# Latent attention of a two-layer trunk in two halves of four heads, with negated scores and an earlier difference of output weights

### What is the reference?

```python
for l in range(DEPTH):
    u = rms_norm(h, norm_mix[l])
    ...
    o_a = hgrn2_mixer(q_a, f_a, i_a, g_a, lbs[l], hgrn_norm[l])
    o_b = short_conv_mixer(b_b, c_b, h_b, conv_w[l], conv_norm[l])
    o_c = mla_mixer(c_q, c_kv, k_pe, cos, sin, mla_q_norm[l], mla_w_uq[l],
                    mla_kv_norm[l], mla_w_ukv[l], mla_out_norm[l])
    mixed = jnp.concatenate([o_a.astype(u.dtype), o_b.astype(u.dtype), o_c.astype(u.dtype)], axis=-1)
    h = h + mixed @ w_out[l]
    h = h + cross_attention(rms_norm(h, norm_cross[l]), rms_norm(mem, norm_mem[l]),
                            xa_wq[l], xa_wk[l], xa_wv[l], xa_wo[l])
    h = h + hier_moe(rms_norm(h, norm_ffn[l]), ...)

def mla_mixer(c_q, c_kv, k_pe, cos, sin, q_norm, w_uq, kv_norm, w_ukv, out_norm):
    q = (rms_norm(c_q, q_norm) @ w_uq).reshape(B_, S_, MLA_HEADS, MLA_NOPE + MLA_ROPE)
    ...
        s = (jnp.einsum('bqhd,bkhd->bhqk', qn, k_nope)
             + jnp.einsum('bqhr,bkr->bhqk', qp, k_rot)).astype(jnp.float32) * scale
        ...
        s = jnp.where(mask, s, MASK_VALUE)
        p = jax.nn.softmax(s, axis=-1).astype(v.dtype)
        return jnp.einsum('bhqk,bkhv->bqhv', p, v)
    ...
    return group_rms_norm(o, out_norm, MLA_HEADS)
```

### What was edited?

The latent attention is split into two halves of four heads. The first half's scores follow the third query job, the second half's follow the values; each half has its own reductions, exponentials, divisions, turned probabilities and outputs. The keys are negated where they are copied, and the scale goes into the norm of the latent queries, so that the reductions are minima whose results are the bias of the exponential as they stand; the cross attention does the same. The wait for the output weight and VectorE's first difference of it (proj_t1) stand ahead of the first query job's rotation. Product op7 moves from before the turned probabilities to after the second half's outputs, in two parts with parts of xv3 and the second sum of squares between. The scales, masks, buffers and counts that follow from this are left out of the diff, and so is the list of jobs with their banks.

```diff
@@ -1233,6 +1236,9 @@
                         mm = channel_tile(o[:, k * S:(k + 1) * S], wq, (2 * n + k) * QROWS, QROWS, lat, chunks=2)
                     mm.then_inc(pe_job, 1)
                 latent_queries(0)
+                for n in range(2):
+                    wait_unit(base, f"out{n}")
+                pe.sem_inc(M["half_done"], 1)
                 block_sums("convss", tb("blk64"), cu, "conv_sq", 1)
                 latent_queries(1)
                 pe.wait_ge(M["state_ready"], in_layer(lay, "state_ready", 1))
@@ -1244,11 +1250,6 @@
                             mm = pe.matmul(o[head, pair * S + ch * CHUNK:pair * S + (ch + 1) * CHUNK], head_states[head, ch - 1, pair],
                                            ql[head, pair, ch * CHUNK:(ch + 1) * CHUNK], start=True, stop=True, tile_position=(HD * odd, HD * odd))
                 mm.then_inc(pe_job, 1)
-                latent_queries(2)
-                for n in range(2):
-                    wait_unit(base, f"out{n}")
-                pe.sem_inc(M["half_done"], 1)
-                latent_queries(3)

                 wait_unit(base, "ukv")
                 pe.wait_ge(M["lat_ready"], in_layer(lay, "lat_ready", 2))
@@ -1258,26 +1259,32 @@
                         hx = (4 * n + 2 * k) * NOPE
                         mm = pe.matmul(o[:, k * S:(k + 1) * S], wkv[:, hx:hx + 2 * NOPE], lat[:, 2], start=True, stop=True)
                     mm.then_inc(pe_job, 1)
+                latent_queries(2)
+
+                def latent_scores(half):
+
+                    pe.wait_ge(M["mla_k"], in_layer(lay, "mla_k", half + 2))
+                    pe.wait_ge(M["mla_q"], in_layer(lay, "mla_q", half + 1))
+                    for n in MLA_SCORES[half]:
+                        o = begin(f"ms{n}")
+                        if n < 4:
+                            for k in range(2):
+                                mm = pe.matmul(o[:, k * S:(k + 1) * S], mqT[:, 2 * n + k, P:S], mkT[:, 2 * n + k], start=True, stop=True)
+                        else:
+                            for k in range(4):
+                                head = 4 * half + k
+                                mm = pe.matmul(o[:, k * P:(k + 1) * P], mqT[:, head, 0:P], mkT[:, head, 0:P], start=True, stop=True)
+                        mm.then_inc(pe_job, 1)
+
+                latent_scores(0)
+                latent_queries(3)
                 free_unit("mq3")
                 block_sums("hgss", tb("blk64"), kl, "hg_sq", 1)
                 for t in range(T):
                     pe.matmul(begin(f"mv{t}")[:, :], lat[:, 2, t * P:t * P + P], wkv[:, MH * NOPE:MH * (NOPE + MV)],
                               start=True, stop=True).then_inc(pe_job, 1)
-
-                wait_emptied(lay, "mk1")
-                pe.wait_ge(M["mla_k"], in_layer(lay, "mla_k", 1))
-                pe.wait_ge(M["mla_q"], in_layer(lay, "mla_q", 1))
-                for n in range(4):
-                    o = begin(f"ms{n}")
-                    for k in range(2):
-                        mm = pe.matmul(o[:, k * S:(k + 1) * S], mqT[:, 2 * n + k, P:S], mkT[:, 2 * n + k], start=True, stop=True)
-                    mm.then_inc(pe_job, 1)
-                for n in range(2):
-                    o = begin(f"ms{4 + n}")
-                    for k in range(4):
-                        mm = pe.matmul(o[:, k * P:(k + 1) * P], mqT[:, 4 * n + k, 0:P], mkT[:, 4 * n + k, 0:P], start=True, stop=True)
-                    mm.then_inc(pe_job, 1)
                 free_unit("mv1")
+                latent_scores(1)

                 rows = pr.rearrange("p t h s -> p t (h s)").rearrange("p t (c k) -> p t c k", c=KC)
                 w11, w12, w21, w22 = query_blocks(lay, ("out0", "out1"))
@@ -1292,43 +1299,58 @@

                     pe.wait_ge(M["out_blocks"], in_layer(lay, "out_blocks", 8 + n))

+                def turn_latent_probabilities(half):
+
+                    for n in range(3):
+                        if n != 1:
+                            pe.wait_ge(M["mla_p"], in_layer(lay, "mla_p", 2 * half + 1 + n // 2))
+                        o = begin(f"mt{2 * half + n if n < 2 else 4 + half}")
+                        for k in range(4):
+                            head = 4 * half + k
+                            mm = pe.transpose(o[:, k * P:(k + 1) * P], mp1[:, head, n * P:(n + 1) * P] if n < 2 else mp0[:, head], ident)
+                        mm.then_inc(pe_job, 1)
+
+                def latent_outputs(half):
+
+                    after(f"mt{4 + half}")
+                    o = begin(f"mo{half}")
+                    for t in range(T):
+                        for k in range(4):
+                            head = 4 * half + k
+                            dst = o[64 * (k % 2):64 * (k % 2) + 64, (k // 2) * S + t * P:(k // 2) * S + (t + 1) * P]
+                            for kt in range(t + 1):
+                                mm = pe.matmul(dst, mV[:, kt, head * MV:(head + 1) * MV], mpt1[half][:, kt, k] if t else mpt0[:, head],
+                                               start=(kt == 0), stop=(kt == t))
+                    mm.then_inc(pe_job, 1)
+
+                def later_values(n0, n1):
+
+                    if True:
+                        mm = part_of_values("xv3", opened("xv3"), lay, n0, n1)
+                        if n1 == 2 * KC:
+                            mm.then_inc(pe_job, 1)
+
+                turn_latent_probabilities(0)
                 pe.wait_ge(M["mixed"], in_layer(lay, "mixed", 2))
                 row_product(begin("op1"), uT[:, 0:4, P:S], w11).then_inc(pe_job, 1)
+                for n in range(2):
+                    wait_unit(base, f"xq{n}")
+                latent_outputs(0)
+                if True:
+                    wait_unit(base, "xv3")
+                    begin("xv3")
+                later_values(0, 4)
+                turn_latent_probabilities(1)
+                block_sums("mss0", tb("blk64"), mqT[:, 4:6], "mla_osq", 1)
+                later_values(4, 8)
+                latent_outputs(1)
                 proj_made(3)
-                row_product(begin("op7"), proj_s3, w12).then_inc(pe_job, 1)
-                wait_unit(base, "xv3")
-                v3 = begin("xv3")
-                part_of_values("xv3", v3, lay, 0, 1)
-
-                pe.wait_ge(M["mla_p"], in_layer(lay, "mla_p", 1))
-                for n in range(4):
-                    o = begin(f"mt{n}")
-                    for k in range(4):
-                        mm = pe.transpose(o[:, k * P:(k + 1) * P], mp1[:, 4 * (n // 2) + k, (n % 2) * P:(n % 2 + 1) * P], ident)
-                    mm.then_inc(pe_job, 1)
-                pe.wait_ge(M["mla_p"], in_layer(lay, "mla_p", 2))
-                for n in range(2):
-                    o = begin(f"mt{4 + n}")
-                    for k in range(4):
-                        mm = pe.transpose(o[:, k * P:(k + 1) * P], mp0[:, 4 * n + k], ident)
-                    mm.then_inc(pe_job, 1)
-                part_of_values("xv3", v3, lay, 1, 4)
-                after("mt5")
-                for n in range(2):
-                    o = begin(f"mo{n}")
-                    wait_unit(base, f"xq{n}")
-                    for t in range(T):
-                        for k in range(4):
-                            hx = 4 * n + k
-                            dst = o[64 * (k % 2):64 * (k % 2) + 64, (k // 2) * S + t * P:(k // 2) * S + (t + 1) * P]
-                            for kt in range(t + 1):
-                                mm = pe.matmul(dst, mV[:, kt, hx * MV:(hx + 1) * MV], mpt1[:, kt, hx] if t else mpt0[:, hx],
-                                               start=(kt == 0), stop=(kt == t))
-                    mm.then_inc(pe_job, 1)
-                part_of_values("xv3", v3, lay, 4, 6)
-                for n in range(2):
-                    block_sums(f"mss{n}", tb("blk64"), mqT[:, 4 + 2 * n:6 + 2 * n], "mla_osq", n + 1)
-                part_of_values("xv3", v3, lay, 6, 2 * KC).then_inc(pe_job, 1)
+                o = begin("op7")
+                row_product(o, proj_s3, w12, chunks=range(2))
+                later_values(8, 12)
+                block_sums("mss1", tb("blk64"), mqT[:, 6:8], "mla_osq", 2)
+                row_product(o, proj_s3, w12, chunks=range(2, 4)).then_inc(pe_job, 1)
+                later_values(12, 2 * KC)

                 pe.wait_ge(M["mixed"], in_layer(lay, "mixed", 3))
                 proj_made(5)
@@ -1831,35 +1853,50 @@
...
+                def latent_exponentials(half):
+
+                    for at, n in enumerate(MLA_SCORES[half]):
+                        t, per, mp = (1, 2, mp1) if n < 4 else (0, 4, mp0)
+                        act.wait_ge(M["mla_neg"], in_layer(lay, "mla_neg", 3 * half + at + 1))
+                        o = job(f"ms{n}")
+                        for k in range(per):
+                            head = per * (n if t else n - 4) + k
+                            x = 8 * t + head
+                            keys = P * (t + 1)
```

(195 more changed lines are left out.)

2 lines of the change are left out of this document (1 added, 1 removed), and 8 rows, old and new, of the table LAYER_JOBS.

### What did one profiled run look like?

The page is one execution under the profiler, slowest core; times in us unless marked ns, Lnnn a source line. Parts: engine busy times, 40 slices in busy tenths (PEclk is TensorE's granted clock), DMA queues, the critical chain, the costliest instruction groups (busy, mean ns, idle before and its releaser), DMA issues.

```text
span 856.3 us, 13118 instructions
## 1 busy us (share of the span) xinstructions
PE 809.4 (95%) x5588; PEld 550.7 (64%) x5588; DVE 389.3 (45%) x672; ACT 181.5 (21%) x417; POOL 14.4 (2%) x21
## 2 busy tenths in 40 slices
PE   9999999999999999989879999999999999789776
PEld 7999977599564666636538898667966445232423
DVE  6679869764662111101105895976475311110102
ACT  2312146312140010010112114641123101000003
POOL 0140000000000000000000000000000000000000
PEclk9999999999999999999989999999999999887998
DMA  9963174296579999999999316537859899999995
GB/s 347 414 254 126 48 308 184 98 385 260 205 293 425 428 425 427 426 427 426 426 420 425 124 51 262 230 121 279 358 210 366 358 430 427 428 427 427 426 420 209
DMA packets 27180, 272.56 MB, mean 318 GB/s; under 512 B 3312, under 2 KB 3824, under 8 KB 9328
## 3 DMA queue, kind: packets, MB, share of 16 engines
q1 hardware_dynamic: 25680, 270.26, 77.1%
q10 hardware_dynamic: 1440, 1.43, 0.6%
HBM read 270.63 MB, written 1.05 MB: 317 GB/s over the span
## 4 chain that ended last, share of the span: by engine, by line
PE 76%; DMA 20%; DVE 2%; ACT 1%; issue 1%; SPq 0%; another core or an unknown queue 0%; DVEq 0%; PEld 0%; PEldq 0%; ACTq 0%
DMA early<-in_expert_units 20%; PE bank L1288 10%; PE bank L763 10%; PE bank L894 8%; PE bank L1141 6%; PE bank L1355 6%; PE bank L934 4%; PE bank L864 3%; PE bank L946 3%; PE bank L1069 3%; PE bank L833 2%; PE bank L1387 2%; PE bank L1368 2%; PE bank L1126 2%; PE bank L1042 1%; PE bank L967 1%
## 5 line engine op out<-in xcount | busy, mean ns | idle before, releaser
L894 PE MATMUL bank<-ring,xT 128*32 128x512 f32 x548 | 67.1, 616 | 15.1 <-DMA ring<-in_expert_units 15.0
L2734 DVE TENSOR_TENSOR hid<-hid,bank 128x256 f32<-128x256 f32 x16 | 6.7, 421 | 148.4 <-ACT hid L1940 148.4
L894 PE MATMUL bank<-early,xT 128*32 128x512 f32 x464 | 59.4, 652 | 13.8 <-DMA early<-in_expert_units 13.7
L946 PE MATMUL bank<-yy,states 128*128 128x512 f32 x112 | 55.0, 620 | 0.0
L894 PEld LDWEIGHTS bank<-ring,xT 128*32 128x32 f32 x548 | 18.1, 111 | 56.4 <-issue 40.7
L2739 DVE COPY yy<-bank 128x512 f32<-128x512 f32 x14 | 9.7, 691 | 97.2 <-PE bank L934 97.2
L864 PE MATMUL bank<-sel,hn 128*128 128x128 f32 x448 | 52.3, 275 | 0.0
L864 PEld LDWEIGHTS bank<-sel,hn 128*128 128x128 f32 x448 | 51.3, 192 | 0.5 <-issue 0.5
L894 PEld LDWEIGHTS bank<-early,xT 128*32 128x32 f32 x464 | 15.0, 115 | 54.6 <-issue 41.7
L763 PE MATMUL bank<-uT,ring 128*128 128x256 f32 x224 | 49.4, 379 | 0.0
L1940 ACT ACTIVATE hid<-bank 128x256 f32<-128x256 f32 x16 | 6.1, 383 | 190.0 <-PE bank L894 190.0
(11 more groups left out here) (416 smaller groups left out, 1368.1 us busy)
## 6 DMA issues: line engine op xcount, KB each, us to landing
ring<-in_expert_units SPq DMA_DIRECT2D x43, 2048.0 KB, 22.8
early<-in_expert_units SPq DMA_DIRECT2D x37, 2048.0 KB, 24.8
ring<-in_fixed_units SPq DMA_DIRECT2D x18, 2048.0 KB, 10.4
ring<-in_fixed_units SPq DMA_DIRECT2D x20, 1024.0 KB, 18.1
early<-in_expert_units SPq DMA_DIRECT2D x11, 1024.0 KB, 38.6
ring<-in_expert_units SPq DMA_DIRECT2D x10, 1024.0 KB, 6.4
early<-in_expert_units SPq DMA_DIRECT2D x10, 512.0 KB, 7.0
ring<-in_expert_units SPq DMA_DIRECT2D x2, 1280.0 KB, 6.3
```

The lines of the kernel that those rows point to most:

```text
L894: mm = pe.matmul(bank[2][32 * e:32 * e + 32, :], xT[:, 2 * n + c, 32 * e:32 * e + 32], w_ahead[:, e] if first and n == 0 and c == 0 and e ...
L946: mm = pe.matmul(sums(t, n)[:, :], turned[:, 4 * odd + t], yy[:, n * 512:n * 512 + 512], start=False, stop=False, skip_group_check=True)
```

### What were the times without the change?

| | |
|---|---|
| median of three executions | 857.52 us |
| the profiled execution, its time | 858.14 us |
| its span | 856.3 us |
| TensorE (PE) busy | 809.4 us, 95% of the span |
| VectorE (DVE) busy | 389.3 us, 45% |
| ScalarE (ACT) busy | 181.5 us, 21% |
| bytes moved | 272.56 MB, mean 318 GB/s |
| chain that ended last | PE 76%, DMA 20%, DVE 2%, ACT 1%, issue 1% |

### What happened to the run time?

The kernel now needs 3.1% more time.

The changed kernel takes 884.99 us (median of four executions, 879.92 to 886.88) against 858.04 us before (the three executions of the table above and a fourth, 856.44 to 858.63): a ratio of 1.0308, 95% interval 1.0261 to 1.0354. It is slower by about 27 us. The profiled execution took 885.96 us, its span is 884.1 us, 27.8 us longer than that of before.

What follows compares the result with a forecast made beforehand. The prediction took TensorE to bound the kernel where the change acts; new waits of 5.5 + 3.2 + 2 x 2.5, about 13.7 us, taken as 12.5, gave 870.0 us, range 863.0 to 875.0.

Steps and rivals of the forecast that it cites:

- Nothing to gain on the path: Latent attention stage: TensorE has no idle time there and no matmul is removed, so almost nothing can be gained.
- The wait behind op7: End of the stage: TensorE waits for VectorE's operations between op7 and op4, 5.5 us in layer 0, 3.2 in layer 1.
- The copies of the turned probabilities: First outputs of the latent attention: three ScalarE copies come only behind the second half's exponentials, about 1.5 us per layer.
- The wait for the output weight: After the first queries: TensorE asks for both halves some 5 us earlier, while transfers still run, about 1 us per layer.
- The overlap: Sum of the new waits in both layers: earlier waits may overlap, so 12.5 us was taken instead of about 13.7.
- The delay reaches the end: Expert weights stream into buffers that TensorE frees, so a delay in this stage moves them and reaches the kernel's end.
- The strongest way to the other side: Expert weight transfers don't move with this stage and absorb its waits; time stays at 857.0 us; within 0.3% had chance 0.06.

### Why the direction was right and the size wrong

The change made the kernel 27 us slower (858.04 to 884.99 us), and 870 us had been forecast, at most 875. The main cause is the late place of one product of the output weight, op7: VectorE's next difference of weights, the memory scaling and the last columns of the mixed rows stand behind it in its instruction list, so TensorE waited 5.10 us in layer 0 and 2.90 in layer 1 for them, and then ran the next product (op4) at a mean clock of 0.69 and 0.53 of full speed. With op7 alone put back behind the first product, undivided, where it also fills the wait for the turned probabilities, the kernel took 869.5 us: 15.5 of the 27 us.

The step of the forecast that failed is its sum: it priced each new wait by its length alone and put nothing for the slower clock behind it, and it took the wait for the output weight at about 1 us per layer. The traces showed 6.5 us for the clock, and 3.06 and 1.89 us for that wait. From the 12.5 us forecast to the 26.5 that the traces show between the first latent queries and the product behind op4 in both layers: 6.5 for the clock, 3.0 for the wait for the output weight, 1.2 for an overlap that didn't come, 1.2 for small waits not listed, 2.5 for smaller pieces, and -0.4 for the two waits that were sized well.

- **Nothing to gain on the path: right.** TensorE had no idle time in this stage before, at full clock. The halves, the negated scores and the 1.9 us of VectorE's work that they save shorten no wait of TensorE's, since there was none.
- **The wait behind op7: right.** 5.5 and 3.2 us had been summed from the durations of VectorE's operations less the eight matmuls of the cross attention's values that cover them; 5.10 and 2.90 were measured. (The cover, 4.48 x 8/20, is 1.8 us and not the 1.7 put down; the eight matmuls took 1.89.)
- **The copies of the turned probabilities: right.** About 1.5 us per layer had been estimated, because ScalarE makes three of them only behind the second half's exponentials; 1.66 and 1.65 were measured, and the chain that ended last runs through these exponentials and copies.
- **The wait for the output weight: right in kind, mis-sized.** About 1 us per layer had been estimated from the fact that transfers still ran at 426 GB/s when TensorE would now ask. It was 3.06 and 1.89 us. The size could have been read: in the trace of the kernel before, the later half was issued at 109.1 us and landed 13.2 us later, at 122.3, and the first query job ended at 119.4. With this wait and the first difference of the weight alone moved back to their old places the kernel took 877.49 us, 7.5 less.
- **The clock behind a wait: left out, and the largest single miss.** Behind the wait of 3.06 us the next two jobs took 1.59 us more than before, and op4 behind the waits of 5.10 and 2.90 us took 1.62 and 3.19 us more, 6.4 us together (with 0.08 behind layer 1's wait for the weight, 6.5), at granted clocks of 0.63, 0.69 and 0.53. With the waits filled by matmuls that no result uses, op4 took 3.54 and 3.53 us at clock 1.00, and the kernel 879.25 us. The Trainium skill's page "TensorE: Matmul & The Clock Gate", Part 1, puts it as "the default state is throttled, and activity releases the throttle"; this trace agrees, with 0.53 of the clock over 6.6 us behind an idle time of 2.90 us.
- **The overlap: wrong.** 13.7 us had been summed and 12.5 taken, because earlier waits may overlap. The waits stand one behind the other on TensorE and added up. There were also small ones that had not been listed: two of 0.30 us per layer, and about 0.2 us with each wait while the matmuls ahead of it run out.
- **The delay reaches the end: right.** The strongest way to the other side was that the transfers of the expert weights absorb it. They moved with TensorE: the first long wait for them began 15.0 us later than before and lasted 37.50 us as before.

With op7 and the wait for the output weight both moved back, the kernel took 864.59 us, 7.0 more than before. This part is put down to the halves as staged here: waits of 0.3 to 0.7 us, 3.5 us in sum, and the pieces around them. No run takes the halves back by themselves, so it is argued from the waits and not shown.

### What carries over to other kernels?

When a product moves later, follow not only its own reader but everything that stands behind that reader in the same engine's list: here the reader took 0.7 us, and 6.2 us of other work in layer 0 had to pass before the next product could start. When the engine that bounds the kernel is to get a new wait of a few us, price the slower clock behind it too, by a row at the lower level. Take the landing time of a transfer from its own row rather than from the rate in a window.

### What did the runs show of the hardware that was not expected?

- An idle time of TensorE of 2.90 us, in a stage that had been busy, was followed by 6.62 us for eight matmuls of 512 columns that take 3.43 at full clock; one of 5.10 us was followed by 5.05. The loss isn't fixed by the length of the wait: with only the wait for the output weight moved back to its old place, the same two waits of 2.90 and 5.10 us were followed by 5.23 and 5.45 us. Behind the waits of 1.66 and 1.89 us the granted clock stayed at 1.00. What decides how long the lower level lasts stays open.
- The changed kernel's executions spread over 7.0 us (879.92 to 886.88), and with only the wait for the output weight moved back also over 7.0 (876.82 to 883.78); with op7 alone put back they spread over 1.8 us, with the waits filled by unused matmuls over 2.7 us, and in the kernel before over 2.2 us. The mean granted clock over an execution goes with it: in the changed kernel it was 0.983 in the fastest execution, 0.980 in the next and 0.973 and 0.972 in the two slowest, and with the wait for the output weight moved back 0.973 in the one of 883.78 us and 0.980 to 0.981 in the other three. That fits a loss behind the waits for op4 that differs between executions; only one execution of each kernel has a trace here, so it is not shown where the slow ones lost their time.
- Matmuls that no result uses, placed in a wait, lowered the median from 884.99 to 879.25 us.
